# Splitting twelve expert blocks in Scatter: from TensorE's transposes to a turned table with ScalarE and GpSimd

## What was changed

The twelve blocks are loaded from the turned table (`fetch`), rounded by ScalarE into the high half (`raise_columns`) and subtracted by GpSimd into the low half (`lower_columns`), the helpers that Retrieve uses. `turn`, `leave`, `upper` and `lower` are gone, and so is the negated identity. The drain behind each group goes as well: VectorE waits for the semaphore of the group's last product instead. A block is loaded one group later than before, once GpSimd has subtracted the block that lay in the buffer.

```diff
     def load(self, sp, n, m):
-        sp.wait_ge(self.turned, (n - self.HEADS) * 2 + 2)
-        sp.dma_start(self.un[m][:], self.u_rows[:, bass.ds(self.block(n), 1), :].rearrange("j a d -> j (a d)")).then_inc(self.un_in[m], 16)
+        sp.wait_ge(self.lowered, n - 1)
+        self.fetch(sp, n, m)
...
+    def fetch(self, sp, n, m, to=None):
+        step, e = divmod(self.block(n), 2)
+        to = self.un[m] if to is None else to
+        sp.dma_start(to[:].rearrange("p k x -> p (k x)"), self.u_columns[step, :, e, :]).then_inc(self.un_in[m], 16)
...
     def hide(self, pe, n, m, half):
-        if n < self.HEADS:
-            pe.wait_ge(self.lowered, n + 1)
-        else:
-            pe.wait_ge(self.lo_out, (n - self.HEADS) * 2 + 4)
+        pe.wait_ge(self.lowered, n + 1)
...
@@ Scatter.prepare
+            ahead.lower_columns(pool, nc.gpsimd, *self.job(0))
...
-            n, m = self.job(0)
-            ahead.turn(pe, n, m, n // 2)
...
-            ahead.upper(act, *self.job(0))
+            ahead.raise_columns(act, *self.job(0))
...
-            ahead.lower(act, *self.job(0))
@@ Scatter.vector
-                dve.wait_ge(self.placed, g - 1)
+                dve.wait_ge(self.copied, 4 * (g - 1))
@@ Scatter.tensor
-        ahead.leave(pe, *self.job(0))
...
-            pe.drain().then_inc(self.placed, 1)
             k = g // 3
             if k < self.JOBS and g % 3 < 2:
                 ahead.hide(pe, *self.job(k), g % 3)
-            if k + 1 < self.JOBS and g % 3 >= 1:
-                n, m = self.job(k + 1)
-                if g % 3 == 1:
-                    ahead.turn(pe, n, m, n // 2)
-                else:
-                    ahead.leave(pe, n, m)
@@ Scatter.scalar
-            if k + 1 < self.JOBS and g % 3 >= 1:
-                (ahead.upper if g % 3 == 1 else ahead.lower)(act, *self.job(k + 1))
+            if k + 1 < self.JOBS and g % 3 == 1:
+                ahead.raise_columns(act, *self.job(k + 1))
...
+    def gpsimd(self, pool):
+
+        for k in range(1, self.JOBS):
+            self.ahead.lower_columns(pool, self.nc.gpsimd, *self.job(k))
@@ Scatter.sync
-            if k + 3 < self.JOBS and g % 3 == 1:
+            if k + 3 < self.JOBS and g % 3 == 2:
                 ahead.load(sp, *self.job(k + 3))
```

More of the change, by code:

```diff
@@ L1694, in __init__ @@
         self.u_columns = expert_u_t
-        self.u_rows = expert_u[0].rearrange("(i j) d -> j i d", j=NKEYS)
         self.dram = core.dram("ahead_dram", [self.BLOCKS, P, 2, HD])
         self.un_in, self.stored = core.sems("ah_un_in", 2, True), core.sems("ah_stored", 2, True)
-        self.turned, self.hi_out, self.left, self.lo_out, self.hidden, self.gelued = (
-            core.sem(f"ah_{n}", True) for n in ("turned", "hi_out", "left", "lo_out", "hidden", "gelued"))
-        self.raised, self.lowered = core.sem("ah_raised", RETRIEVE), core.sem("ah_lowered", RETRIEVE)
+        self.raised, self.lowered, self.hidden, self.gelued = (
+            core.sem(f"ah_{n}", True) for n in ("raised", "lowered", "hidden", "gelued"))
     def place_heads(self):
@@ L1709, in place_heads @@
         self.hide_bank = (self.core.bank[7], self.core.bank[2])
-        self.un_first = at("ah_un_first", 180, [P, D])
+        self.un_first = at("ah_un_first", 180, [P, KD, P])
     def place_scatter(self):
         at = self.core.at
-        self.un = [self.un_first, at("ah_un_sc", 184, [P, D])]
+        self.un = [self.un_first, at("ah_un_sc", 184, [P, KD, P])]
         self.g = [at(f"ah_g_sc{m}", 197 + 1.25 * m, [P, HD]) for m in range(2)]
         self.ut_hi, self.ut_lo = ([hh[:, :, DENSE + m * P:DENSE + (m + 1) * P] for m in range(2)] for hh in (self.h.hi, self.h.lo))
-        self.turn_bank, self.hide_bank = self.core.bank[0:2], self.core.bank[2:4]
-    def ut(self, ut, m, q):
-        return ut[m][:, 4 * q:4 * q + 4, :]
+        self.hide_bank = self.core.bank[2:4]
     def block(self, n):
@@ L1728, in load_columns @@
         sp.wait_ge(self.hidden, n * 2 + 2)
-        step, e = divmod(self.block(n), 2)
-        sp.dma_start(self.un[m][:].rearrange("p k x -> p (k x)"), self.u_columns[step, :, e, :]).then_inc(self.un_in[m], 16)
+        self.fetch(sp, n, m)
     def raise_columns(self, act, n, m):
@@ L1742, in load @@
     def load(self, sp, n, m):
-        sp.wait_ge(self.turned, (n - self.HEADS) * 2 + 2)
-        sp.dma_start(self.un[m][:], self.u_rows[:, bass.ds(self.block(n), 1), :].rearrange("j a d -> j (a d)")).then_inc(self.un_in[m], 16)
+        sp.wait_ge(self.lowered, n - 1)
+        self.fetch(sp, n, m)
     def load_first(self, sp):
-        m = self.HEADS % 2
         sp.wait_ge(self.hidden, (self.HEADS - 2) * 2 + 6)
-        sp.dma_start(self.un_first[:], self.u_rows[:, self.block(self.HEADS), :]).then_inc(self.un_in[m], 16)
+        self.fetch(sp, self.HEADS, self.HEADS % 2, self.un_first)
+    def fetch(self, sp, n, m, to=None):
+        step, e = divmod(self.block(n), 2)
+        to = self.un[m] if to is None else to
+        sp.dma_start(to[:].rearrange("p k x -> p (k x)"), self.u_columns[step, :, e, :]).then_inc(self.un_in[m], 16)
     def store(self, sp, n, half):
@@ L1784, in hide @@
         last.then_inc(self.hidden, 1)
[L1786 to L1799, removed]
     def gelu(self, act, n, half, first=False):
@@ L1807, in prime_tensor @@
     def prime_tensor(self, pe):
-        pe.sem_inc(self.turned, 4)
         pe.sem_inc(self.hidden, 4)
     def prime_scalar(self, act):
-        act.sem_inc(self.lo_out, 2)
         act.sem_inc(self.gelued, 2)
@@ L2048, in _ @@
         chunk(0)
-        nc.scalar.activation(t.minus[:], t.ident[:], ACT.Copy, scale=-1.0)
         chunk(1)
@@ L2226, in __init__ @@
         self.w = [core.at(f"sc_w{s}", 64 - 64 * s, [P, NKEYS, B]) for s in range(2)]
-        self.copied, self.hot_dve, self.placed, self.evicted = (core.sem(f"sc_{n}") for n in ("copied", "hot_dve", "placed", "evicted"))
+        self.copied, self.hot_dve, self.evicted = (core.sem(f"sc_{n}") for n in ("copied", "hot_dve", "evicted"))
         self.stored, self.first_stored = core.sems("sc_stored", 2), core.sem("sc_first_stored")
@@ L2572, in _ @@
         scatter.store(sp, scatter.TILES - 1, 0, scatter.FIRST_STEPS, scatter.first_stored)
-        sp.wait_ge(scatter.placed, scatter.GROUPS)
+        sp.wait_ge(scatter.copied, 4 * scatter.GROUPS)
         scatter.stored_first(sp)
@@ L2623, in rows @@
                 refill(c, s, 2 * k + 8, v_all, v_row, 3 + k, v_row_in)
-        pool.wait_ge(scatter.placed, scatter.GROUPS - 1)
+        scatter.gpsimd(pool)
+        pool.wait_ge(scatter.copied, 4 * (scatter.GROUPS - 1))
         pool.wait_ge(indexed, 1)
@@ L2629, in _ @@
             gather(u_all, u_row[k], 2, k, u_row_in[k])
-        pool.wait_ge(scatter.placed, scatter.GROUPS)
+        pool.wait_ge(scatter.copied, 4 * scatter.GROUPS)
         with pool.Fori(0, NSTEP // 2 - 1) as i:
@@ L2702, in among @@
                 if g == FIRST_TURN + 1:
-                    pe.wait_ge(ahead.lo_out, 2 * (ahead.BLOCKS - ahead.HEADS) + 2)
                     pe.wait_ge(ahead.gelued, 2 * ahead.BLOCKS + 2)
@@ L3254, in decoder_layer @@
         t.mask, t.tri = core.keep("mask", [P, P], BF16), core.keep("tri", [P, P])
-        t.minus = core.keep("minus", [P, P], F32R)
         t.iota16 = core.keep("iota16", [P, TOPK])
```

## What the kernel has to compute

```python
def peer(h, w_query, sub_keys, expert_u, expert_v):
    q = (hf @ w_query).reshape(n, PEER_HEADS, 2, PEER_HALF)
    scores = jnp.einsum('nhpd,hpkd->nhpk', q, sub_keys)
    s_top, i_top = lax.top_k(scores, PEER_TOPK)
    ...
    best_s, best_pos = lax.top_k(cand_s, PEER_TOPK)
    idx = jnp.take_along_axis(cand_i, best_pos, axis=-1)
    gates = jax.nn.softmax(best_s, axis=-1)
    ...
        u = jnp.take(expert_u, idx_blk, axis=0)
        act = jax.nn.gelu(jnp.einsum('thkd,td->thk', u, h_blk))
        vv = jnp.take(expert_v, idx_blk, axis=0)
        return jnp.einsum('thk,thkd->td', g_blk * act, vv)
```

## The kernel as it stood

| | |
|---|---|
| time, median of 3 runs | 2951.24 us (2950.57 to 2951.73) |
| span of the profiled execution | 2947.2 us (the profile gives no other time for it) |
| busy over the span: PE, DVE, ACT, POOL | 97%, 82%, 38%, 42% |
| Scatter's loop | about 1077 to 1283 us of the span |
| in that stretch: PE, DVE, ACT, POOL busy | 194.0, 185.0, 117.6, 3.0 us of 206 |
| granted clock of TensorE in it | 0.98 |

### One profiled run, no edit

How to read it: one execution, slowest core, us unless ns; L and a number is a source line. 1 busy time by engine, 2 the same in 40 slices (tenths; PEclk the granted TensorE clock), 3 DMA queues, 4 the chain that set the end, 5 groups by cost and what they waited for, 6 DMA issues and landing times.

```text
span 2947.2 us, 48734 instructions
## 1 busy us (share of the span) xinstructions
PE 2850.5 (97%) x16467; PEld 2523.1 (86%) x16467; DVE 2427.2 (82%) x4619; ACT 1119.2 (38%) x2218; POOL 1226.7 (42%) x987
## 2 busy tenths in 40 slices
PE   6999999999999989999999999999999999999997
PEld 4888888878888889988888898899889888888896
DVE  6446666675589999979999989889989899999898
ACT  6121444533456655542333333333332333333233
POOL 0001000010178820026666656555555566655564
PEclk9999999999999999999999999999999999999999
DMA  7425444244211128799999999999999999999999
GB/s 264 160 96 192 135 119 119 95 142 152 101 55 39 36 77 276 244 341 371 357 361 370 369 339 352 335 332 358 343 337 343 357 366 364 366 362 350 356 364 283
DMA packets 348742, 764.96 MB, mean 260 GB/s; under 512 B 21340, under 2 KB 177592, under 8 KB 343232
## 3 DMA queue, kind: packets, MB, share of 16 engines
q0 software_dynamic: 117296, 423.15, 38.4%
q1 hardware_dynamic: 223600, 336.18, 33.8%
q10 hardware_dynamic: 7712, 3.93, 0.4%
HBM read 688.82 MB, written 74.36 MB: 259 GB/s over the span
## 4 chain that ended last, share of the span: by engine, by line
PE 38%; DVE 13%; DMA 6%; issue 6%; PEld 5%; POOL 2%; DVEq 1%; ACT 1%; POOLq 0%; PEldq 0%; ACTq 0%; SPq 0%
PE psum L2655 17%; PE psum L2648 17%; DMA ex_v_row<-in_expert_v,ex_row 4%; PEld psum L1783 3%; DVE ex_u_row L2904 3%; DVE acc L2916 3%; PE psum L203 2%; PEld psum L2336 2%; DMA w_dram<-sc_w 1%; DVE rt_rest L2080 1%; DVE ex_v_lo L2899 1%; DVE h_lo L2895 1%; DVE rt_top_f L2079 1%; DVE rt_top_f L2088 1%; DMA ex_u_row<-in_expert_u,ex_row 1%
## 5 line engine op out<-in xcount | busy, mean ns | idle before, releaser
L2606 POOL DMA_INDIRECT ex_u_row<-in_expert_u,ex_row x384 | 420.3, 1095 | 732.3 <-DVE ex_dot L2904 411.4
L2606 POOL DMA_INDIRECT ex_v_row<-in_expert_v,ex_row x384 | 533.8, 1390 | 158.5 <-issue 109.7
L2916 DVE SCALAR_TENSOR_TENSOR acc<-ex_v_row,ex_coef,acc 128x1024 f32<-128x1024 f32 x381 | 489.3, 1284 | 45.8 <-DMA ex_v_row<-in_expert_v,ex_row 45.3
L2904 DVE CUSTOM_DVE_ANT_0 ex_u_row<-ex_u_row,h_rows 128x1024 f32<-128x1024 f32 x384 | 466.8, 1216 | 7.1 <-DMA ex_u_row<-in_expert_u,ex_row 6.8
L2655 PE MATMUL psum<-ex_v_hi,ex_c_lo 128*128 128x512 f32 x1260 | 341.7, 393 | 12.4 <-DVE ex_v_lo L2899 12.3
L2655 PE MATMUL psum<-ex_v_lo,ex_c_hi 128*128 128x512 f32 x1260 | 339.2, 391 | 0.0
L2655 PE MATMUL psum<-ex_v_hi,ex_c_hi 128*128 128x512 f32 x1260 | 338.7, 391 | 0.0
L2648 PE MATMUL psum<-h_hi,h_lo 128*128 128x320 f32 x1696 | 285.1, 310 | 10.0 <-DVE acc L2978 8.5
L2655 PEld LDWEIGHTS psum<-ex_v_hi,ex_c_lo 128*128 128x128 f32 x1260 | 234.4, 188 | 61.9 <-issue 15.7
L2648 PE MATMUL psum<-h_lo,h_hi 128*128 128x320 f32 x1696 | 283.4, 310 | 0.0
L2648 PE MATMUL psum<-h_hi 128*128 128x320 f32 x1696 | 283.3, 310 | 0.0
(11 more groups left out here) (386 smaller groups left out, 5279.8 us busy)
## 6 DMA issues: line engine op xcount, KB each, us to landing
ex_vn<-in_expert_v SPq DMA_DIRECT2D x64, 1024.0 KB, 7.3
ex_un<-in_expert_u_t SPq DMA_DIRECT2D x42, 1024.0 KB, 8.5
ex_w<-w_dram SPq DMA_DIRECT2D x64, 640.0 KB, 9.9
w_dram<-sc_w SPq DMA_DIRECT2D x9, 4096.0 KB, 14.9
gm_wm<-in_w_mod SPq DMA_DIRECT2D x14, 1024.0 KB, 5.5
pj_raw<-in_w_in SPq DMA_DIRECT2D x11, 1024.0 KB, 7.3
ex_un<-in_expert_u_t SPq DMA_DIRECT2D x22, 512.0 KB, 7.5
pr_wm<-in_w_mod SPq DMA_DIRECT2D x8, 1024.0 KB, 14.2
```

The lines of the kernel that those rows point to most:

```text
L2606: nc.gpsimd.indirect_dma_start(to[:], None, all_rows, bass.IndirectOffsetOnAxis(row[s][:, col:col + 1], 0)).then_inc(done, 16)
L2904: nc.vector.tensor_tensor_reduce(out=u_row[k % 3][:], in0=u_row[k % 3][:], in1=h_rows[:, k % 3, :], scale=1.0, scalar=0.0, op0=ALU.mult, o ...
L2916: nc.vector.scalar_tensor_tensor(out=to, in0=v_row[k % 3][:], scalar=coef[:, k:k + 1], in1=to, op0=ALU.mult, op1=ALU.add).then_inc(row_use ...
```

## Expected

In Scatter the pace was to pass from TensorE to VectorE: -13 us of waits, +25 us of holds and +0.5 us gave about +12.5 us, so 2963 us, with a range of 2938 to 2968 us.

## Measured

The kernel now needs 0.60% more time.

The changed kernel took 2967.83 us (median of four runs, 2964.99 to 2968.41) where the kernel before took 2950.90 us in the same comparison: a ratio of 1.0060, with a 95% interval of 1.0046 to 1.0074. It is slower, by some 17 us. The profiled execution is the one of 2964.99 us; its span is 2963.2 us, 16.0 us longer than that of before.

What follows compares the result with a forecast made beforehand.

Steps and rivals of the forecast that it cites:

- The main cause: Scatter's loop: GpSimd's added subtraction of 128x1024 float32 excludes VectorE's products, on the engine then setting the pace; 25 us.
- The size of a hold: Scatter's loop: each of eleven GpSimd subtractions holds VectorE for about 2.3 us, 25 us together.
- The gain of 13 us: Scatter: with TensorE relieved of transposes and drains, VectorE no longer waits for it; at most 13.1 us won.
- The subtraction ahead of the loop: Ahead of Scatter's loop: the twelfth subtraction may cost up to 2 us more; 0.5 us in the sum.
- Nothing takes it up: Behind Scatter: nothing absorbs the about +12.5 us, since the experts start from Scatter's last store.
- The way to the other side: Scatter: GpSimd's subtraction runs beside VectorE's products without holding them; 13 us stay won, 2938 us; chance of faster 0.28.
- the two operands in SBUF: Scatter: all VectorE products have two operands in SBUF, and such a product and a GpSimd cast exclude each other.

## Review

### Why the prediction was right on the side and too low in the size

**The main cause, as forecast.** The change was forecast to be slower because GpSimd's subtraction of 128x1024 float32 excludes VectorE's products with two operands in SBUF, on an engine that has become the pacemaker. That is what happened, and it is shown, not argued: in the loop VectorE's products lasted 22.0 us longer than undisturbed ones; with the twelve subtractions taken out of the changed kernel it took 2936.51 us, 0.38% under the kernel before (ratio 0.9962, interval 0.9948 to 0.9976); with them it took 2967.83 us, 0.60% over it (ratio 1.0060); and the subtraction alone, added to the kernel before, cost 0.53% (2964.92 us, ratio 1.0053). With half of each subtraction the time was that of before (2949.39 against 2949.36 us). In the changed kernel TensorE waited only 0.2 us for the low halves that GpSimd delivers, so that their lateness is not the cause.

**The size of a hold: nearly right.** A hold is the time for which a VectorE product waits until GpSimd's subtraction has ended. The forecast was 2.3 us for each of eleven subtractions in the loop, 25 us. Measured were 22.0 us, 2.0 us each: a held product lasts 3.06 to 3.40 us in place of 1.22 us, so that VectorE loses 1.8 to 2.2 us for a subtraction of 2.4 us.

**The gain of 13 us: the step that failed.** The prediction took off 13 us, nearly all of VectorE's 13.1 us of waits for TensorE, as if TensorE, relieved of transposes and drains, could never be late again; it said nothing of what the holds would do to TensorE. Without the subtractions that is true: the waits were 0.6 us and the loop 14.2 us shorter. With them 5.6 us of waits stayed, so that the term was -7.5 us. A hold can leave TensorE idle for 4.12 us; the 32 small products that follow then run at a granted clock of 0.50 and take 3.60 us where a group at full clock took 2.01 us, and TensorE is late for VectorE. With 2.3 us of products that nothing reads put on TensorE in every three groups, it idled for 0.89 us at the same place and the granted clock was 1.00; the waits behind holds were gone (1.1 us stayed, ahead of the first hold) and the loop got 3.0 us shorter. The lengths of the loop agree: without subtractions it was 189.4 us, so holds that merely delay VectorE would make it 189.4 + 22.0 = 211.4 us at most, and it was 217.1 us. So the loss has fed on itself: the holds cost 22.0 us, and 4.5 us of waits came back behind them.

**The subtraction ahead of the loop: undersized.** The stretch that leads to the loop holds the twelfth subtraction. It was named as costing up to 2 us, and only 0.5 us went into the sum. Measured were 2.8 us: a VectorE operation of 0.43 us in the chain that leads to Scatter lasted 2.41 us, which is 1.98 us, and the 24 transposes behind it on TensorE took 5.31 us in place of 4.49 us, at a granted clock of 0.53 in place of 0.63. Without the subtraction that stretch was 21.1 us, against 20.8 us before and 23.6 us after.

**Nothing takes it up: right.** The stretch ahead of the loop and the loop itself lost 2.8 + 13.5 = 16.3 us, and the whole span 16.0 us. Put together, the sum of -13 + 25 + 0.5 = +12.5 us became -7.5 + 22.0 + 2.8 = +17.3 us (the 3 us too many for the holds hid part of the two terms that were too favourable, by luck); the 1.0 us by which that exceeds 16.3 us is not assigned to anything.

The forecast was 2963 us with a range to 2968 us. The time of 2967.83 us lies at that upper edge, and the ratio of 1.0060 applied to the 2951.24 us given at first makes 2968.9 us, just beyond it. The rise was 17 us where 12 us were forecast. The way to the other side, a subtraction that runs beside VectorE's products unhindered, would have given the 2938 us named for it: the kernel without subtractions took 2936.51 us.

**What the exclusion hangs on.** The prediction put it down to the two operands in SBUF. VectorE's products in Scatter are of a half-width type as well, and no run separated the two; an earlier stage in the trace of the changed kernel does. GpSimd and VectorE, in order of time:

```profile
623.53 4.70 POOL L451 TENSOR_TENSOR mg_w_lo<-mg_raw,mg_w_hi 128x2048 fp32r<-128x2048 f32 x1 [42.79 <-ACT mg_w_hi L430]
...
626.45 0.69 DVE L525 TENSOR_TENSOR mg_part<-psum,mg_gate 128x512 f32<-128x512 f32 x1 [0.41 <-PE psum L608]
627.24 1.55 DVE L529 TENSOR_TENSOR mg_part<-mg_part,mg_part 128x512 f32<-128x512 f32 x1
...
632.68 0.69 DVE L529 TENSOR_TENSOR mg_part<-mg_part,mg_part 128x512 f32<-128x512 f32 x1
```

Beside GpSimd's subtraction, which ends at 628.23 us, a float32 operation with one operand in PSUM and one in SBUF lasts its usual 0.69 us, while one with both operands in SBUF lasts 1.55 us in place of 0.69 us and ends 0.56 us behind the subtraction. So the half-width type is not needed for a hold. By the Trainium skill (SBUF — State Buffer, "Who interferes with whom") it is the two operands. The trace agrees, with these 1.55 us against 0.69 us.

What stays open: that the half clock alone makes TensorE late rests on one trace with and one without the added products, and the times of those two kernels do not separate.

### What to carry to other kernels

An operation on an idle engine is not off the critical path if it excludes the engine that is on it: before moving work to GpSimd, look in the trace for pairs of overlapping VectorE and GpSimd operations and compare their lengths with the undisturbed ones, first where VectorE's operation has both operands in SBUF. The price was most of the length of GpSimd's operation (2.0 of 2.4 us), paid by VectorE, so it must be smaller than what the move frees on VectorE's path: here about 2.0 us were paid in three groups for 1.1 us of waits. A gain counted as "the waits of the pacemaker go" should be taken only after asking what the new stalls do to the engine that it waited for.

### What was not expected of the hardware

GpSimd did not have to wait for a gap in VectorE's queue: with products standing back to back, the subtraction issued at 1109.49 us waited only for the product that was running and went ahead of the next one, which began at 1110.54 us. GpSimd paid 0.94 us for that (3.34 us in place of 2.40 us), VectorE 2.15 us (3.37 in place of 1.22).

The kernel with more work on TensorE had the shorter loop, by 3.0 us. Behind 4.12 us without work TensorE's granted clock was 0.50; with products that nothing reads in that place, and 0.89 us without work, it was 1.00, and over the loop 0.98 in place of 0.92.
